# Turning tiles by DMA instead of by TensorE, with half-chunk gates and a fourth row buffer

**Profiler page.** One profiled execution on the slowest core, in us unless ns is written; L12 is line 12 of the kernel. 1 busy time (PEld: TensorE's weight loads), 2 busy tenths in 40 slices (PEclk: granted clock), 3 DMA queues, 4 the chain that ended last, 5 costly groups with the idle time before them and its releaser, 6 DMA issues.

```text
span 1087.8 us, 18176 instructions; the slowest of 8 cores (1078.3 to 1087.8 us)
## 1 busy us (share of the span) xinstructions
PE 954.0 (88%) x5954; PEld 491.6 (45%) x6056; DVE 792.4 (73%) x1006; ACT 667.5 (61%) x979; POOL 330.6 (30%) x327
## 2 busy tenths in 40 slices
PE   1576679899999899899999899898999899998996
PEld 1554334453545345443555344443545344543543
DVE  3867739739985689639975699649965799559947
ACT  3743276657656765757656675767556766667444
POOL 2670103511253014411253115411353116401450
PEclk9687789899999999999999999999999999999998
DMA  7871510317704381318604480418413570328423
GB/s 205 224 163 59 78 23 1 102 54 170 179 1 156 78 186 47 117 39 186 162 17 139 88 203 22 136 26 208 136 57 100 119 191 1 98 39 210 123 94 155
DMA packets 34907, 119.50 MB, mean 110 GB/s; under 512 B 4160, under 2 KB 5888, under 8 KB 34816
## 3 DMA queue, kind: packets, MB, share of 16 engines
q1 hardware_dynamic: 21712, 76.85, 20.8%
q0 software_dynamic: 10800, 33.10, 18.3%
q10 hardware_dynamic: 2304, 8.39, 3.0%
HBM read 88.50 MB, written 33.55 MB: 112 GB/s over the span
## 4 chain that ended last, share of the span: by engine, by line
DVE 38%; PE 34%; issue 15%; ACT 6%; DMA 4%; POOL 1%; DVEq 1%; ACTq 0%; SPq 0%; POOLq 0%
PE ps_all L1319 9%; DVE SA L845 7%; PE ps_all L1298 7%; PE ps_all L1312 5%; DVE late L845 4%; DVE late L789 4%; PE ps_all L1490 4%; DVE late L686 3%; DVE late L803 3%; PE ps_all L1511 3%; DVE late L818 3%; DVE late L804 2%; PE ps_all L1287 2%; DVE yaT L834 2%; DMA xn<-x 2%
## 5 line engine op out<-in xcount | busy, mean ns | idle before, releaser
L1319 PE MATMUL ps_all<-hT,wi 128*128 128x512 bf16 x1608 | 369.5, 381 | 17.9 <-DVE late L818 6.9
L1319 PEld LDWEIGHTS ps_all<-hT,wi 128*128 128x128 bf16 x1664 | 159.0, 98 | 201.0 <-issue 22.6
L1490 PE MATMUL ps_all<-late,Gt 128*128 128x512 bf16 x868 | 208.8, 383 | 18.3 <-DVE late L818 13.8
L1118 POOL DMA_DIRECT2D late<-x x56 | 47.9, 855 | 339.9 <-DVE late L818 337.2
L1490 PEld LDWEIGHTS ps_all<-late,Gt 128*128 128x128 bf16 x896 | 81.4, 98 | 124.5 <-issue 39.2
L732 DVE TENSOR_SCALAR hb<-xn,st_in 128x1024 bf16<-128x1024 f32 x72 | 74.3, 1036 | 65.5 <-POOL st_in L1106 63.8
L818 DVE SCALAR_TENSOR_TENSOR late<-ps_all,st_out,gpost 128x1024 f32<-128x1024 f32 x64 | 82.1, 1283 | 46.6 <-ACT st_out L463 43.4
L1298 PE MATMUL ps_all<-wi,hT 128*128 128x384 bf16 x512 | 96.3, 334 | 6.4 <-DVE Um L737 3.3
L438 ACT ACTIVATE PT<-ps_all 128x1024 bf16<-128x1024 f32 x64 | 65.4, 1022 | 52.2 <-PE ps_all L1427 52.1
L845 DVE TENSOR_TENSOR_SCAN SA<-Up 96x1040 f32<-96x1040 bf16 (+1 forms) x32 | 93.1, 2910 | 0.5
L407 ACT ACTIVATE hT<-ps_all 128x1024 bf16<-128x1024 bf16 x64 | 65.4, 1022 | 44.3 <-PE ps_all L1287 43.6
(11 more groups left out here) (150 smaller groups left out, 1503.0 us busy)
## 6 DMA issues: line engine op xcount, KB each, us to landing
xn<-x SPq DMA_DIRECT2D x67, 512.0 KB, 4.4
late<-x POOLq DMA_DIRECT2D x56, 512.0 KB, 5.8
out<-late SPq DMA_DIRECT2D x56, 512.0 KB, 3.7
Gt<-w_in ACTq DMA_DIRECT2D x16, 512.0 KB, 6.5
xn<-mem SPq DMA_DIRECT2D x8, 512.0 KB, 4.8
late<-w_out POOLq DMA_DIRECT2D x8, 256.0 KB, 10.8
hT<-x SPq DMA_DIRECT2D x4, 512.0 KB, 6.9
out<-hT SPq DMA_DIRECT2D x4, 512.0 KB, 2.6
```

What stands on the lines that cost most here:

```text
L1319: ins = e.matmul(bank.v([[1, 512]], off=512 * h), lhsT=wi.v([[1, 128]], off=dc * 2048 + col), rhs=hT.v([[1, 512]], off=dc * 1024 + 512 * h ...
L1490: ins = e.matmul(bank.v([[1, 512]], off=512 * h), lhsT=Gt.v([[1, 128]], off=c * 1024 + j * 128), rhs=wo.v([[1, 512]], off=c * 1024 + 512 * ...
```

**Starting point.**

- time, median of 3 runs (lowest to highest): 1103.05 us (1086.68 to 1123.5)
- the profiled execution: its time, and the span of its slowest core: 1089.5 us, 1087.8 us
- spans of the 8 cores: 1078.3 to 1087.8 us
- TensorE busy (matmul): 954.0 us, 88%
- VectorE busy: 792.4 us, 73%
- ScalarE busy: 667.5 us, 61%
- GpSimd busy: 330.6 us, 30%
- moved by DMA: 119.50 MB, mean 110 GB/s
- the chain that ended last, by engine: VectorE 38%, TensorE 34%, issue 15%, ScalarE 6%, DMA 4%

**Computes.**

```python
def reference(x, mem, g_pre, w_in, ...):            # x (32, 2048, 1024), mem (32, 256, 1024)
    h = rmsnorm(x, g_pre)
    proj = h @ w_in                                  # 1024 -> 2048
    val, gate = proj[..., :1024], proj[..., 1024:]
    u_pool, u_ssm, q = val[..., :384], val[..., 384:768], val[..., 768:]
    y_pool = pool_mixer(u_pool, w_pool, pool_scale)  # causal window means of 2, 4, 8, 16, less identity, small map
    y_ssm = s5_mixer(u_ssm, ...)                     # 24 groups of 16 channels: B, complex scan over time, C,
                                                     # gelu, then z = y @ w_glu; z[:384] * sigmoid(z[384:])
    y_att = memory_attention(q, mem, g_mem, w_kv)    # 4 heads into 256 memory tokens
    y = concat([y_pool, y_ssm, y_att]) * silu(gate)
    return x + rmsnorm(y @ w_out, g_post)
```

**Patch.** All row blocks of tiles 1 to 7, and u and y of every tile, are transposed by DMAs from SBUF to SBUF, which SyncE issues in its queue among the loads and stores. The TensorE transposes and the ScalarE copies of these are gone; the row blocks of the first tile and the memory rows stay with TensorE. A scaled row block now keeps its `hb` buffer until its DMA has landed. The last two gate chunks are computed by halves, first the low half of both, and the DMA of row block 0 of the next tile waits for that, the one of row block 4 for the end of both chunks. A fourth row buffer, in the place of the attention's exponentials, holds row blocks 3 and 7 of a tile; row block 3 of the next tile is squared ahead of the last silu, and on GpSimd the roots of the next tile's first three row blocks stand ahead of the last pooling gate. The GLU groups of tile n-1 move one place forward in the loop.

```diff
+        xn.append(Area(PT_t[:]))
...
+        xbuf, xprev, free = {}, {}, [0, 1, 2]
+        held = [None] * 4
+        for f in fronts:
+            k = 3 if f[0] == "x" and f[1] > 0 and f[2] in (3, 7) else free.pop(0)
+            if k < 3:
+                free.append(k)
+            xbuf[f], xprev[f], held[k] = k, held[k], f
...
+            def turn_h(n, j):
+                k = fpos["x", n, j] % 2
+                e.wait_ge(fr_h.sem, fr_h.at("x", n, j))
+                if j == 0:
+                    e.wait_ge(hT_low.sem, hT_low.at(n - 1))
+                elif j == 4:
+                    e.wait_ge(gmm.sem, gmm.at(n - 1, 7))
+                e.dma_start(out=hT.v([[1024, 8], [1, 128]], off=j * 128), in_=hb[k].v([[128, 8], [1, 128]]),
+                            transpose=True).then_inc(hT_dma[k].sem, 16)
+
+            def turn_u(n, c):
+                e.wait_ge(um_cp.sem, um_cp.at(n, 7))
+                if n > 0:
+                    e.wait_ge(glu_mm.sem, glu_mm.at(n - 1, 5))
+                e.dma_start(out=Ug[c].v([[128, 8], [1, 128]]), in_=Um.v([[128, 8], [1, 128]], off=c * 1024),
+                            transpose=True).then_inc(ug_dma[c].sem, 16)
+
+            def turn_y(n, c):
+                e.wait_ge(gelu.sem, gelu.at(n, c))
+                e.dma_start(out=Ug[c].v([[128, 8], [1, 128]]), in_=Um.v([[128, 8], [1, 128]], off=c * 1024),
+                            transpose=True).then_inc(yg_dma[c].sem, 16)
...
-            for n in range(1, N):
-                q0 = fpos["x", n, 0] if tiles[n][1] else fpos["m", tiles[n][0], 0]
-                for f in fronts[q0 + 3:fpos["x", n, 7] + 1]:
-                    load_front(f)
+            for c in range(3):
+                turn_u(0, c)
+            for n in range(N):
+                new = n + 1 < N and tiles[n + 1][1] == 0
+                if n > 0:
+                    for j in range(8):
+                        turn_h(n, j)
+                        if 2 <= j < 4:
+                            load_front(("x", n, j + 4))
+                    for c in range(3):
+                        turn_u(n, c)
+                    if n + 1 < N:
+                        q0 = fpos["x", n, 7] + 1
+                        for f in fronts[q0:q0 + 3]:
+                            load_front(f)
+                    for j in range(8):
+                        store(n - 1, j)
+                elif N > 1:
+                    for j in range(3):
+                        load_front(("x", 1, j))
+                turn_y(n, 0)
+                if new:
+                    for j in range(1, 3):
+                        load_front(("x", n + 1, j))
+                turn_y(n, 1)
                 if n + 1 < N:
-                    q0 = fpos["x", n, 7] + 1
-                    for f in fronts[q0:q0 + 3]:
-                        load_front(f)
-                for j in range(8):
-                    store(n - 1, j)
+                    load_front(("x", n + 1, 3))
+                turn_y(n, 2)
+                if n + 1 < N:
+                    for j in range(4, 6):
+                        load_front(("x", n + 1, j))
...
             for n in range(1, N):
                 new = n + 1 < N and tiles[n + 1][1] == 0
                 for j in range(8):
-                    if j + 3 < 8:
-                        front_rstd(("x", n, j + 3))
-                    if 1 <= j <= 6:
-                        ssm_gate(n - 1, j - 1)
+                    if j < 4:
+                        front_rstd(("x", n, j + 4))
+                    if j < 6:
+                        ssm_gate(n - 1, j)
...
                 pool_gate(n, 1)
+                if n + 1 < N:
+                    for j in range(3):
+                        front_rstd(("x", n + 1, j))
                 pool_gate(n, 2)
                 if n + 1 < N:
                     halo_move(n)
-                    for j in range(3):
-                        front_rstd(("x", n + 1, j))
+                    front_rstd(("x", n + 1, 3))
...
+            def last_gates(n):
+                for h in range(2):
+                    gate_half(n, 6, h)
+                    gate_half(n, 7, h)
...
             for n in range(1, N):
                 new = n + 1 < N and tiles[n + 1][1] == 0
                 for j in range(8):
-                    transposes(("x", n, j))
-                    if j >= 1:
-                        if j <= 6:
-                            glu(n - 1, j - 1)
-                        u_block(n, j - 1)
-                u_block(n, 7)
+                    if j < 6:
+                        glu(n - 1, j)
+                    u_block(n, j)
                 q_chunk(n, 0)
-                u_transpose(n, 0)
-                u_transpose(n, 1)
                 q_chunk(n, 1)
-                u_transpose(n, 2)
                 state_in(n, 0)
...
                 gate_chunk(n, 5)
-                gate_chunk(n, 6)
-                y_transpose(n, 2)
-                gate_chunk(n, 7)
+                last_gates(n)
```

More of the change, by code:

```diff
@@ L115, in build_nc @@
         Gt = sb("Gt", 8 * 1024, BF16)
-        PT_t = raw("PT", 1024, F32)
-        PT = Area(PT_t[:].bitcast(BF16))
-        attg = Area(PT_t[:])
+        PT_t = raw("PT", 1028, F32)
+        PT = Area(PT_t[:, 0:1024].bitcast(BF16))
+        attg = Area(PT_t[:, 0:1024])
+        xn.append(Area(PT_t[:]))
         yaT = sb("yaT", 2 * 1024, BF16)
         ld = sb("ld", 512, F32)
-        st_in = sb("st_in", 12, F32)
+        st_in = sb("st_in", 16, F32)
         st_out = sb("st_out", 8, F32)
@@ L186, in build_nc @@
         hTf = hT.base.bitcast(F32)
-        xt = xn + [Area(hTf[:, 1024 * k:1024 * k + 1024]) for k in range(4)] + [attg]
+        xt = xn[:3] + [Area(hTf[:, 1024 * k:1024 * k + 1024]) for k in range(4)] + [attg]
         def sig(name, keys, unit=1):
@@ L240, in build_nc @@
         wo_scaled = sig("wo_scaled", range(3))
-        x_ld = [sig(f"x{k}_ld", [f for q, f in enumerate(fronts) if q % 3 == k], 16) for k in range(3)]
+        x_ld = [sig(f"x{k}_ld", [f for f in fronts if xbuf[f] == k], 16) for k in range(4)]
         fr_sq = sig("front_sq", fronts)
-        eps_col = sig("eps_column", range(3))
+        eps_col = sig("eps_column", range(4))
         fr_r = sig("front_rstd", fronts)
         fr_h = sig("front_h", fronts)
-        fr_t = sig("front_transposed", fronts)
-        hT_cp = sig("hT_copied", [(n, j) for n in tn for j in range(8)])
+        fr_t = sig("front_transposed", [f for f in fronts if f[0] == "m" or f[1] == 0])
+        hT_cp = sig("hT_copied", [(0, j) for j in range(8)])
+        hT_dma = [sig(f"hT_turned{k}", [f for q, f in enumerate(fronts) if q % 2 == k and f[0] == "x" and f[1] > 0], 16)
+                  for k in range(2)]
         memT_cp = sig("memT_copied", [(b, j) for b in range(NB) for j in range(2)])
@@ L254, in build_nc @@
         um_cp = sig("u_copied", [(n, j) for n in tn for j in range(8)])
-        utr = sig("u_transposed", [(n, c) for n in tn for c in range(3)])
-        ug_cp = sig("ug_copied", [(n, c) for n in tn for c in range(3)])
+        ug_dma = [sig(f"u{c}_turned", tn, 16) for c in range(3)]
         qmm = sig("q_matmul", [(n, a) for n in tn for a in range(2)])
@@ L266, in build_nc @@
         gmm = sig("gate_matmul", [(n, k) for n in tn for k in range(8)])
+        hT_low = sig("hT_low_read", tn)
         gate = sig("gate_silu", [(n, k) for n in tn for k in range(8)])
@@ L275, in build_nc @@
         gelu = sig("y_gelu", [(n, c) for n in tn for c in range(3)])
-        ytr = sig("y_transposed", [(n, c) for n in tn for c in range(3)])
-        yg_cp = sig("yg_copied", [(n, c) for n in tn for c in range(3)])
+        yg_dma = [sig(f"y{c}_turned", tn, 16) for c in range(3)]
         glu_mm = sig("glu_matmul", [(n, u) for n in tn for u in range(6)])
@@ L318, in load_front @@
             def load_front(front):
-                q = fpos[front]
                 kind, n, j = front
-                if q >= 3:
-                    e.wait_ge(fr_h.sem, fr_h.at(*fronts[q - 3]))
+                k = xbuf[front]
+                if xprev[front]:
+                    e.wait_ge(fr_h.sem, fr_h.at(*xprev[front]))
+                if k == 3 and j == 3:
+                    e.wait_ge(att_g.sem, att_g.at(n - 1, 1))
                 src = rows(x_d, n, j) if kind == "x" else mem_d[n, j * 128:(j + 1) * 128, :]
-                e.dma_start(out=xn[q % 3].v([[1, 1024]]), in_=src).then_inc(x_ld[q % 3].sem, 16)
+                e.dma_start(out=xn[k].v([[1, 1024]]), in_=src).then_inc(x_ld[k].sem, 16)
             def store(n, j):
@@ L343, in sync_program @@
             load(gpost, gpost_d.partition_broadcast(128), gpost_ld)
-            for f in fronts[8:13]:
+            for f in fronts[8:10]:
                 load_front(f)
-            for n in range(1, N):
-                q0 = fpos["x", n, 0] if tiles[n][1] else fpos["m", tiles[n][0], 0]
-                for f in fronts[q0 + 3:fpos["x", n, 7] + 1]:
-                    load_front(f)
-                if n + 1 < N:
```

(123 more changed lines are left out.)

29 lines of the change are left out of this document (4 added, 25 removed).

**Forecast.** TensorE was taken to bound the stretch changed. A gross gain of 63 us less 20 us of latency gave a net gain of about 43 us from 1089.5 us, about 1047, stated as 1050 us, range 1010 to 1110 us.

**Outcome.** Run time went up by 0.77%.

The changed kernel takes 1096.89 us in the median of 5 runs (1095.66 to 1099.7). Its ratio to the kernel before is 1.0077, with a 95% interval of 1.0058 to 1.0096: slower by 0.8%. Some executions of the kernel before ran with a lower granted clock on part of the cores, its median of 1103.05 us among them; the ratio leaves these out, and without them the kernel before takes about 1089 us.

A forecast was written before the change was run, and what follows sets the result against it.

The forecast's parts named there:

- the term for latency: Transposing DMAs' landings at the first fill and the two blocks without a GLU group show some 3 us per tile, 20 us in all.
- The landing itself: A transposing DMA moves half the bytes of a 512 KB load that lands after 4.4 us; estimated to land after 4 us.
- the gain of 63 us: Gross gain from transposes taken off TensorE (25 us and some 22 us) and half of its waits for scaled blocks (16 us).
- The row blocks' share, 25 us: On TensorE, the transposes of 56 row blocks at 0.45 us each go, 25 us.
- 22 us for the transposes of u and y: On TensorE, transposes of y and u, busy for 14.6 and 14.1 us, go; some 22 us of it real.
- 16 us for half of the waits for scaled blocks: With the row buffer and earlier roots, half of the transposes' 32.5 us of waiting for scaled row blocks goes, 16 us.
- ScalarE's copies "mostly off the path": ScalarE's copies were taken to lie mostly off the path; no gain in us was given for them.
- The pace of 2.6 us per block: Two row blocks share two buffers: landing, scaling and hand-overs take about 2.6 us per block, matching TensorE's 2.59 us.
- The strongest way to the other side: Transposing DMAs land after 8 us or more; blocks cost over 4.5 us, tile fronts grow some 12 us; about 1150 us.

**Why the prediction was wrong.**

The forecast was 1050 us: a gain of 63 us from work and waits that go, less 20 us of new latency. The kernel before takes about 1089 us, the changed kernel took 1096.9 us, slower by 0.8%. Both terms were wrong: the gain was 38 us and the cost 47 us.

**The main cause.** The row blocks' DMAs took TensorE's work off a path on which their landing then lay. With these DMAs left out and nothing put in their place the changed kernel took 1049.6 us, so they cost 47 us. TensorE's waits for landed row blocks are 43.3 us, where the kernel before waited 12.1 us for scaled ones; of the 47 us, 38 are these waits (43.3 less the 5.6 us that stay at the first boundary without any turning), and the other 9 us are not isolated. With the row blocks given back to TensorE the kernel took 16 us less than the changed one, while TensorE was busy for 22 us more (948.6 against 926.7).

**The first step that failed** is the term for latency: "the first fill and the two blocks without a GLU group then show some 3 us per tile, 20 us in all". It was 47 us. The landing itself was sized well, 4 us against a median of 3.9, but it was taken as a constant that starts when a block is scaled. The trace shows two places where it does not.

- At the boundary between tiles the turn of block 0 was issued 3.5 us after the load that had waited for the same block. SyncE works through its program in order, and the load of block 5, ahead of the turn, waited for the second scaling; this order accounts for 2.0 of the 3.5 us, and the low half of the gate chunks, for which the turn waits too, for the rest. Putting the loads of blocks 4 and 5 behind the turns of blocks 0 and 1 brought 14 us and ended most of the waiting at the boundaries after the first.
- A load just ahead in the same queue lengthens a landing: block 0's took 4.4 to 5.7 us with one and 3.0 to 4.2 us without. Without the loads of half the row blocks the median fell from 3.9 to 3.1 us, and the kernel was 21 us faster than the changed one. Of the remaining 26 us up to the kernel that does not turn its rows, 16 us are waits: one of 1.6 to 2.5 us at the last block of every tile, 13 us together, and 8.3 us at the first boundary in place of 5.6. At the last block TensorE has no GLU group left to do. Its scaling does not wait for a buffer there: in one tile VectorE comes to it at 694.44 us straight from other work and takes 1.46 us, and the u projection that needs the turned block starts at 700.12 us.

**The second step that failed** is the gain of 63 us. The row blocks' share, 25 us, was sized well: the kernel without any turning of rows is 31 us faster than the one with the rows on TensorE. The rest, 22 us for the transposes of u and y and 16 us for half of the waits for scaled blocks, was not there: the kernel with all of the change but the turned rows was 7.5 us faster than the kernel before, not 38. Of the 32.5 us of waits, 20.4 us lie in the first 195 us, ahead of the tiles whose row blocks the change touches, so only 12.1 us were there to be had. The turns of u and y were not measured alone, and why so little is left of them stays open. What the traces show against it is the wait for silu.

**A cost put at nothing: the waits for silu.** They grew from 4.7 to 14.6 us, and stand at 15.8 us with the rows on TensorE and with rows not turned at all, so the turned rows do not cause them. At the boundary looked at, ScalarE does three squares, a gelu and two table loads of 1.28 us each ahead of the silu of gate chunk 5, in both kernels. Before, TensorE needed this silu after the whole of chunk 6 and a transpose, with 16 matmuls still to come; with the last two chunks done by halves it needs it after half of chunk 6, with 24 to come. No run put the whole chunks back, so what the halves cost is not shown.

**That the kernel without turned rows took 1049.6 us**, just the forecast, is chance: it has none of the 20 us of latency, and a gain of 38 us instead of 63.

**ScalarE's copies "mostly off the path"**: this fits, since TensorE waited only 2.7 us for them in the tiles of the kernel before.

**The pace of 2.6 us per block** held for the first blocks of a tile: u projections start at 574.64, 577.23 and 579.83 us in one tile of the changed kernel, 2.6 us apart, and the next but one came late, after a landing of 6.5 us.

**The strongest way to the other side** was named as landings of 8 us or more, with 1150 us (its own 12 us in each of seven tiles, added to 1047, make 1131). So long a landing was not needed: with a median of 3.9 us the kernel was already slower, since the landings stood at the start and the end of every tile, and the gain that they had to beat was 38 us and not 63.

Not isolated: how much TensorE's low clock took. After the 2.49 us wait at one boundary the granted clock was 0.50 from 695.5 to 698 us, its lower level of 1.2 GHz, and the u projection took 2.72 instead of 1.46 us; the medians of the two dies are 0.943 and 0.951 over the span, against 0.957 and 0.961 before. How much of the boundary belongs to the two scalings that lie beside the pooling gate was not tried either.

**What to carry to other kernels.**

Moving work from a busy engine to DMA trades busy time for a landing (here 31 us for 47), so look first for what else that engine can do during the landing, above all at the first and last block of a loop. Here SyncE issued a DMA only when everything ahead of it in its program had had its wait fulfilled: put the transfer that an engine waits for ahead of prefetches that wait for something later (14 us here). Before planning a change of this kind, leave the moved work out once: here that one kernel took 1049.6 us, so some 38 us were to be had at the most, and the landings cost 47. And measure the parts of a change one by one: the parts besides the turned rows, forecast at 38 us, brought 7.5.

**What the hardware showed.**

By an estimate from the DMA queues, a turned block costs the DMA engines about twice what plain bytes cost. Between the changed kernel and the one without row turns SyncE's queue differs by 59,136 packets and 14.68 MB, which is 1,056 packets for each turn of 0.26 MB, and by 35.4% of 1095.3 us less 28.7% of 1048.1 us, 87 us, or 1.55 us of all 16 engines for a turn. Before, 76.85 MB took 20.8% of 1087.8 us, 0.77 us for as many bytes. SyncE itself took 1.22 us at the least to issue a turn, and 0.33 us for the fastest of the plain loads. With the loads of half the row blocks left out, a turn of 128x1024 bf16 landed 3.1 us after its issue in the median. The Trainium skill, "Advanced Engine Details and Errata", section "X-Bar Transpose (TRN2)", says that transposing DMAs are as fast as regular ones; these rows do not agree (1.55 us against 0.77 us).

Two scalings on VectorE took 3.76 us where a GpSimd tensor operation of 2.75 us lay beside them, and 0.75 us each where GpSimd did only the small roots. Of the two it is the second that was long: it started at 686.56 us, just after the GpSimd operation (686.36 us), and ended at 689.66 us, 0.55 us after that one's end. The Trainium skill, "SBUF — State Buffer", section "Who interferes with whom", says that a VectorE operation in a two-port mode and a GpSimd operation block each other for a whole instruction; this trace agrees as to the blocking (3.10 us for the second scaling in place of 0.75), and no row shows in which mode the scaling ran. Three roots on GpSimd, moved beside the window sums, took 4.60 us in place of 1.89.
